# Moving search steps, choices and low halves of queries behind the down quarters of a SwiGLU, in a one-core decoder layer

## The chip, the cores and the metric

The kernel runs on one core of one Trainium2 chip. The metric is the device time of one execution in microseconds (us). The core's engines run their own instruction queues, each in order: TensorE (PE, matrix products), VectorE (DVE), ScalarE (ACT), GpSimd (POOL) and SyncE (SP, which here only starts transfers). They wait for each other through semaphores.

## The reference, cut to what matters

One layer of a hybrid decoder is computed for 1024 prompt tokens and 64 sample tokens (8 requests of 8 tokens with 4096 cached keys each): SwiGLU, a mixer (sparse attention and a short convolution), a second SwiGLU, a gated embedding and a last norm. The sparse attention scores the keys with a small indexer and keeps the best 256 of them:

```python
x = x + 0.5 * swiglu(rms_norm(x, g_ffn1), w1_gate, w1_up, w1_down)
mixed, state = mixer(rms_norm(x, g_mix) @ w_in)
x = x + mixed @ w_out
x = x + 0.5 * swiglu(rms_norm(x, g_ffn2), w2_gate, w2_up, w2_down)
...
score = jnp.einsum('bth,bthl->btl', w, jax.nn.relu(logits))
score = jnp.where(adm[None], score, -jnp.inf)
_, idx = lax.top_k(score, topk)
valid = idx <= qpos[None, :, None]
```

## The kernel before, in words

**Chunks and products.** The 1088 tokens lie in three chunks: chunks 0 and 1 of 288 tokens (together group 0, whose tiles are called `xa`, `ha`) and chunk 2 of 512 (group 1, `xb`, `hb`). Every float32 weight tile is split by ACT (`split`, L873) into a rounded part and by POOL (`split`, L799) into the remainder, and each product is three matmuls (`split_mm`, L1590 to L1592). A product of one weight tile with one chunk is issued in parts, the events `("p", ...)`: two parts in chunks 0 and 1, four in chunk 2. The down projection of a pair of hidden tiles is issued in quarters, the events `("d", ...)`: `down` on PE writes two output tiles into two alternating PSUM banks, and `add` on DVE (L1228) adds each to x. PE waits for the add before the previous one (`acc_done`), so a late add stops PE.

**The order.** `Plan.order` makes one list of events. Every engine walks the same list and issues its own share of each event, so the list is the order on all engines at once; no engine passes an instruction that waits. In `one_chunk` the quarters of a pair stand ahead of the four up parts of every second hidden tile: the last gate part and the first three up parts are each followed by a quarter. In `two_chunks` the quarters of chunk 0 and those of chunk 1 fill eight parts in a row; then eight parts have none.

**Weaving.** `weave(main, groups, first, last)` lays side work between the parts. Group number k goes behind part number `k * len(spots) // len(groups)`:

```python
    near = lambda i: False
    spots = [i for i, e in enumerate(main) if e[0] == "p" and not near(i)][first:last]
```

Two weaves carry the work that the change touches. **The first**, in the first SwiGLU of group 1 (`one_chunk(0)`), lays 135 groups on 112 places: the sample attention (steps `kq`, `ex`, `vt`, `vp`, nine for each pair of requests), the 32 steps of search A (`bt`), then the prompt attention of blocks 0 to 3 and the mixing. **The second**, in the second SwiGLU of group 0 (`two_chunks(1, ...)`), lays 118 groups on 153 places: the rest of search B1, search B2 and the prompt attention of blocks 4 to 7.

**The side work.** A search step `bt` finds one more bit of the 256th best score of 128 rows each in two blocks. For B1 and B2 DVE counts one block (`shared_bit`, L1295) while ACT counts the other (`signs`, L999), and DVE then sets the bit (`shared_choice`, L1329 to L1334), which needs ACT's count. `exact`, `room`, `ties` and `pick` settle the choice (`exact_level`, `places_left`, `number_ties` L1380 and L1382, `choose` L1388 to L1392). A prompt unit (block, head) is: `qk` on PE (`logits`, L1775 and L1776) into PSUM bank 5, its mask and maximum on DVE (L1484), the exponential on ACT (L1028), `ptr` on PE (`transposes`, L1789) with the copy by ACT (L1040), and `pv` on PE (L1807) with `attended` on DVE (L1523, L1525). There is one bank for the logits: each `qk` waits until DVE has read the one before (`smax_done`). `qb` and `ql` make the rounded part of the queries on ACT (`queries`, L1019) and the remainder on DVE (`queries`, L1504); the first `qk` of a half waits for `ql` (`q_ready`). Ahead of the first `ql` of either group DVE clears the query blocks with four memsets (L1501). A sample step `kq` (`sample_qk`, L1824 and L1829) uses bank 5 too and waits for DVE's reading of the step before (L1532).

**Behind a whole product.** After the last part of an up product, DVE multiplies the hidden tile (L1127), waits for ACT's rounding (L923) and takes the remainder (L1129), and only then comes to the side work that stands behind that part.

Of the kernel before, what the change touches and what calls it, by code (L numbers as in the profile page):

```python
# [5 lines left out]
f32, f32r, bf16, i32 = mybir.dt.float32, mybir.dt.float32r, mybir.dt.bfloat16, mybir.dt.int32  # L6
# [47 lines left out]
def group(b):  # L54
    return int(b > 3)


def lcol(b):

    return NS + 128 * b if b < 4 else 128 * (b - 4)  # L60
# [15 lines left out]
def qk_pieces(b):  # L76
    return even_pieces(128 * (b + 1), 512)


def page_groups(b):  # L80
    return [(o, min(4, b + 1 - o)) for o in range(0, b + 1, 4)]
# [10 lines left out]

def weave(main, groups, first=0, last=None):

    near = lambda i: False
    spots = [i for i, e in enumerate(main) if e[0] == "p" and not near(i)][first:last]
    at = {}
    for k, g in enumerate(groups):
        at.setdefault(spots[min(len(spots) - 1, k * len(spots) // max(len(groups), 1))], []).extend(g)
    out = []  # L100
    for i, e in enumerate(main):
        out.append(e)
        out += at.get(i, [])
    return out


class Plan:
# [86 lines left out]
    def prompt(self, blocks):  # L194

        units = [(b, r) for b in blocks for r in range(8)]
        groups = []
        for s in range(len(units) + 2):
            now, one = [units[i] if 0 <= i < len(units) else None for i in (s, s - 1)]
            qk = [("qk", *now, i) for i in range(len(qk_pieces(now[0])))] if now else []  # L200
            tr = [("ptr", *one, i) for i in range(len(page_groups(one[0])))] if one else []
            pv = [("pv", *units[i]) for i in (s - 3, s - 2)] if s > 2 and s % 2 else []
            if s == 0:
                groups += [[("qb", now[0], 0), ("qb", now[0], 1)], [("ql", now[0], 0), ("ql", now[0], 1)], []]
            elif now and now[1] == 4 and now[0] + 1 in blocks:
                groups += [[("qb", now[0] + 1, 0)], [("ql", now[0] + 1, 0)]]
            elif now and now[1] == 0:
                groups += [[("qb", now[0], 1)], [("ql", now[0], 1)]]
            for i in range(max(len(qk), len(tr), 1)):
                groups.append(qk[i:i + 1] + (pv if i == 0 else []) + tr[i:i + 1])  # L210
        return groups
# [174 lines left out]
    def n(self, kind, *key):  # L386

        return self.count[kind][key]

    def total(self, kind):  # L390
        return len(self.count.get(kind, ()))
# [51 lines left out]
def program(nc, t_in, t_out, x_spill, idx_flat, kv_flat):  # L443
    plan = Plan()
    events, products, n, total = plan.events, plan.products, plan.n, plan.total
    in_at = {(key[0], c): pn for pn, (kind, w, c, key) in enumerate(products) if kind == "in"}
    last_in = (in_at[N_IN - 1, 1], in_at[N_IN - 1, 2])
    ctx = ExitStack()
    with ctx:
        def at(name, shape, dt, offset):  # L450
            return nc.alloc_sbuf_tensor_at(name, shape, dt, offset=16512 + offset)

        def sem(name):
            return ctx.enter_context(nc.semaphore(name))
# [20 lines left out]
        mx2, cnt, reached, room = small[:, 24:28].rearrange("p (a b) -> p a b", b=2), small[:, 28:36], small[:, 36:38], small[:, 38:40]  # L475
# [65 lines left out]
        ties = [at("ties_a", [128, 512], fp16, XNA + 18176), at("ties_b", [128, 1024], fp16, XNB + 28928)]  # L541
# [7 lines left out]
        qb_lo = [[at(f"qb_lo{g}{s}", [128, 2, 2, 128], f32r, q_at[g] + 4096 * s + 2048) for s in range(2)] for g in range(2)]  # L549
# [44 lines left out]
        prod_done, silu_done, hmul_done, hhi_done, h_ready = sem("prod_done"), sem("silu_done"), sem("hmul_done"), sem("hhi_done"), sem("h_ready")  # L594
# [13 lines left out]
        v_t, v_copied, masks_ready = sem("v_t"), sem("v_copied"), sem("masks_ready")  # L608
        top_step, smask_ready = sem("top_step"), sem("smask_ready")
        s_cand_ready, s_signs_added, b_cand_ready, b_signs_added = sem("s_cand_ready"), sem("s_signs_added"), sem("b_cand_ready"), sem("b_signs_added")  # L610
        q_hi_done, q_ready, qs_step, qs_ready = sem("q_hi_done"), sem("q_ready"), sem("qs_step"), sem("qs_ready")
        qk_done, smax_done, max_step, nb_done, exp_done, ri_done, dg_done = sem("qk_done"), sem("smax_done"), sem("max_step"), sem("nb_done"), sem("exp_done"), sem("ri_done"), sem("dg_done")
        tr_done, pt_done, pv_done, inv_done, o_done = sem("tr_done"), sem("pt_done"), sem("pv_done"), sem("inv_done"), sem("o_done")
# [2 lines left out]
        s_tr, s_pt, s_pv, s_ov, s_sum = sem("s_tr"), sem("s_pt"), sem("s_pv"), sem("s_ov"), sem("s_sum")  # L616
# [170 lines left out]
        @block.gpsimd  # L787
        def _(pool):
            g_ = nc.gpsimd

            def begin():
                g_.memset(ones[:, :], 1.0)
                g_.memset(eps[:, :], 1e-6).then_inc(memset_done, 1)
                g_.memset(iqbd[:, :, :], 0.0).then_inc(prep_zero, 1)

            def split(l):
                slot, name = plan.items[l]
                pool.wait_ge(hi_done, l + 1)
                g_.tensor_tensor(lo[slot][:, :, :], raw[l % 2][:, :, :], hi[slot][:, :, :].bitcast(f32), ALU.subtract).then_inc(lo_done, 1)  # L799

            def scale(k, c, m):
                if k < 4 and m in POOL_LO:
                    g = GROUP[c]
                    pool.wait_ge(xn_hi_done, n("xn_hi", k, c, m))
                    g_.tensor_tensor(xn_lo[g][:, m, own(c)], xnf[g][:, m, own(c)], xn_hi[g][:, m, own(c)].bitcast(f32), ALU.subtract).then_inc(xn_pool, 1)

            def pad(kc):
                if kc == 0:
                    pool.wait_ge(xnf_done, n("scale", 1, 1, KT - 1))
                    g_.memset(S0[0:64, HALF:HW], NEG).then_inc(s0_pad, 1)  # L810

            def sample_queries():
                pool.wait_ge(prod_done, last_in[0] + 1)
                pool.wait_ge(rope_done, n("rope", T_V - 1, 0))
                g_.memset(qs[:, :, :], 0.0).then_inc(qs_step, 1)
                pool.wait_ge(qs_step, 1)
                for gg in range(4):
                    for h in range(2):
                        for b in range(2):
                            src = attn[0][64 * h:64 * h + 64, gg, 0:NS].rearrange("p (q b t) -> p q b t", b=2, t=DT)  # L820
                            last = g_.tensor_copy(qs[64 * h:64 * h + 64, :, 64 * b + 32 * h + 8 * gg:64 * b + 32 * h + 8 * gg + 8], src[:, :, b, :])
                last.then_inc(qs_ready, 1)
                pool.wait_ge(qs_ready, 1)

            def mix(g, j):
                pool.wait_ge(mix_hi, 8 * g + 2 * j + 2)
                g_.tensor_tensor(xn_lo[g][:, 4 + j, :], convf[g][:, j, :], xn_hi[g][:, 4 + j, :].bitcast(f32), ALU.subtract).then_inc(mixc_ready, 1)

            def embed(g):
                for kt in range(2):  # L830
                    pool.wait_ge(pe_hi_done, 2 * g + kt + 1)
                    last = g_.tensor_tensor(pe_lo[g][kt][:, :], pe_raw[g][kt][:, :], pe_hi[g][kt][:, :].bitcast(f32), ALU.subtract)
                last.then_inc(pe_ready, 1)

            does = {"begin": begin, "sp": split, "scale": scale, "sil": pad, "qs": sample_queries,
                    "mix": mix, "pe": embed}
            for e in events:
                if e[0] in does:
                    does[e[0]](*e[1:])
# [239 lines left out]
        def _(dve):  # L1079
            v = nc.vector  # L1080
# [414 lines left out]
            def queries(b, half):  # L1495
                g = group(b)
                dve.wait_ge(q_hi_done, n("qb", b, half))
                if b in (0, 4) and half == 0:
                    for s in range(2):
                        for h in range(2):  # L1500
                            v.memset(qb_lo[g][s][64 - 64 * h:128 - 64 * h, h, :, :].bitcast(f32), 0.0)  # L1501
                for h in range(2):
                    rows = slice(64 * h, 64 * h + 64)
                    last = v.tensor_tensor(qb_lo[g][half][rows, h, :, :], attn[g][rows, 2 * half:2 * half + 2, lcol(b):lcol(b) + 128],  # L1504
                                           qb_hi[g][half][rows, h, :, :].bitcast(f32), ALU.subtract)
                last.then_inc(q_ready, 1)
# [454 lines left out]
```

## Time and profile before

| | |
|---|---|
| median of three runs | 2514.05 us (2510.67 to 2518.96) |
| the profiled execution | 2514.1 us |
| its span, first to last instruction | 2512.3 us |
| PE busy | 94% |
| DVE, ACT, POOL busy | 48%, 44%, 36% |

The profile comes from one execution. Busy time is the union of an engine's instructions; a matmul's record overlaps the next one, so PE's durations are not its pace. A row of a timeline gives the start, the length, the engine, the line, the operation and, in brackets, the idle time ahead of it and what ended it.

### The profile page before, as it was taken

How to read it: one execution, taken by the hardware profiler on the slowest of the kernel's cores; microseconds unless marked ns; L12 is line 12 of the kernel's file. 1: busy time of each engine (PE TensorE's matmuls, PEld its weight loads, DVE VectorE, ACT ScalarE, POOL GpSimd, SP SyncE). 2: the span in 40 equal slices, each digit the busy share in tenths (PEclk: the TensorE clock that was granted, in tenths of full speed). 3: DMA queues.
4: the chain of work that ended last, by engine and by line, in shares of the span. 5: the costliest groups of instructions: out<-in, count | busy, mean ns of one | idle time of the engine just before them, and what ended most of it. 6: DMA issues, size and time to landing. Idle time of an engine off the chain costs nothing.

```text
span 2512.3 us, 39752 instructions
## 1 busy us (share of the span) xinstructions
PE 2373.0 (94%) x14790; PEld 2080.1 (83%) x14790; DVE 1216.6 (48%) x3033; ACT 1100.5 (44%) x1860; POOL 913.7 (36%) x449
## 2 busy tenths in 40 slices
PE   6999999989999999889999988899999999999998
PEld 6999999867886676667876988788999988888887
DVE  3232223534777776644556677674342423322344
ACT  4223222643553444456463546765652333322432
POOL 5334333413443222223443422223224545544441
PEclk9999999999999999889999999999999999999999
DMA  5333244564656765111421211112123222322222
GB/s 187 98 115 115 95 138 160 195 203 136 216 169 214 227 193 168 67 49 65 145 95 68 94 59 51 51 51 69 67 68 107 86 93 98 103 102 92 94 83 80
DMA packets 162243, 286.85 MB, mean 114 GB/s; under 512 B 16129, under 2 KB 102402, under 8 KB 157954
## 3 DMA queue, kind: packets, MB, share of 16 engines
q1 hardware_dynamic: 159360, 280.58, 33.8%
q10 hardware_dynamic: 2690, 3.72, 0.4%
q8 instruction: 118, 1.93, 0.3%
q14 instruction: 75, 0.61, 0.1%
HBM read 273.90 MB, written 52.29 MB: 130 GB/s over the span
## 4 chain that ended last, share of the span: by engine, by line
PE 74%; DVE 10%; ACT 6%; issue 4%; DMA 2%; POOL 2%; DVEq 1%; ACTq 0%; SPq 0%
PE ps L1590 22%; PE ps L1592 21%; PE ps L1591 21%; PE ps L1807 1%; PE ps L1858 1%; PE ps L1789 1%; PE ps L1829 1%; ACT w_hi L873 1%; DMA raw<-in_w_gu 1%; DVE ps L1127 1%; POOL d_lo L799 1%; PE ps L1725 1%; POOL w_lo L799 1%; ACT L918 1%; PE ps L1838 1%
## 5 line engine op out<-in xcount | busy, mean ns | idle before, releaser
L799 POOL TENSOR_TENSOR w_lo<-raw,w_hi 128x1024 fp32r<-128x1024 f32 x250 | 601.5, 2407 | 1039.2 <-ACT w_hi L873 1038.7
L1590 PE MATMUL ps<-xna_hi,w_hi 128*128 128x288 f32 x2000 | 602.7, 301 | 16.0 <-DVE xna_lo L1115 5.1
L1591 PE MATMUL ps<-xna_lo,w_hi 128*128 128x288 f32 x2000 | 594.4, 297 | 0.0
L1592 PE MATMUL ps<-xna_hi,w_lo 128*128 128x288 f32 x2000 | 594.3, 297 | 0.0
L1590 PEld LDWEIGHTS ps<-xna_hi,w_hi 128*128 128x128 f32 x2000 | 381.5, 191 | 29.2 <-issue 13.6
L1590 PE MATMUL ps<-xnb_hi,w_hi 128*128 128x512 f32 x1000 | 402.1, 402 | 0.0
L1592 PE MATMUL ps<-xnb_hi,w_lo 128*128 128x512 f32 x1000 | 392.9, 393 | 0.0
L1591 PE MATMUL ps<-xnb_lo,w_hi 128*128 128x512 f32 x1000 | 392.3, 392 | 0.0
L1591 PEld LDWEIGHTS ps<-xna_lo,w_hi 128*128 128x128 f32 x2000 | 381.3, 191 | 0.3
L1592 PEld LDWEIGHTS ps<-xna_hi,w_lo 128*128 128x128 f32 x2000 | 380.5, 190 | 0.0
L799 POOL TENSOR_TENSOR d_lo<-raw,d_hi 128x1024 fp32r<-128x1024 f32 x90 | 218.3, 2427 | 438.5 <-ACT d_hi L873 438.4
L873 ACT ACTIVATE w_hi<-raw 128x1024 fp32r<-128x1024 f32 x250 | 263.2, 1054 | 131.1 <-DMA raw<-in_w_gu 113.6
L1228 DVE SCALAR_TENSOR_TENSOR xa<-ps,xa 128x288 f32<-128x288 f32 x352 | 155.1, 454 | 184.5 <-PE ps L1592 183.6
L1590 PEld LDWEIGHTS ps<-xnb_hi,w_hi 128*128 128x128 f32 x1000 | 190.1, 190 | 51.0 <-issue 13.9
L1590 PE MATMUL ps<-ha_hi,d_hi 128*128 128x288 f32 x704 | 214.4, 305 | 18.1 <-DVE xa L1228 16.2
L1592 PEld LDWEIGHTS ps<-xnb_hi,w_lo 128*128 128x128 f32 x1000 | 189.4, 189 | 40.9
L1591 PEld LDWEIGHTS ps<-xnb_lo,w_hi 128*128 128x128 f32 x1000 | 189.9, 190 | 36.7
L1591 PE MATMUL ps<-ha_lo,d_hi 128*128 128x288 f32 x704 | 209.5, 298 | 0.0
L1592 PE MATMUL ps<-ha_hi,d_lo 128*128 128x288 f32 x704 | 209.5, 298 | 0.0
L1228 DVE SCALAR_TENSOR_TENSOR xb<-ps,xb 128x512 f32<-128x512 f32 x176 | 120.1, 690 | 171.7 <-PE ps L1592 170.5
L873 ACT ACTIVATE d_hi<-raw 128x1024 fp32r<-128x1024 f32 x90 | 94.8, 1054 | 175.8 <-PE ps L1592 167.5
L1590 PEld LDWEIGHTS ps<-ha_hi,d_hi 128*128 128x128 f32 x704 | 134.0, 190 | 22.8 <-DVE xa L1228 20.3
(313 smaller groups left out, 3482.8 us busy)
## 6 DMA issues: line engine op xcount, KB each, us to landing
raw<-in_w_gu SPq DMA_DIRECT2D x176, 512.0 KB, 3.5
raw<-in_w_d SPq DMA_DIRECT2D x88, 512.0 KB, 3.5
raw<-in_w_ring SPq DMA_DIRECT2D x74, 512.0 KB, 3.5
kv_flat<-in_vk_pages SPq DMA_DIRECT2D x256, 128.0 KB, 3.1
pages<-kv_flat SPq DMA_DIRECT2D x64, 512.0 KB, 5.4
idx_flat<-in_idx_pages SPq DMA_DIRECT2D x256, 32.0 KB, 2.3
idxp<-idx_flat SPq DMA_DIRECT2D x8, 1024.0 KB, 7.3
x_spill<-xa SPq DMA_DIRECT2D x4, 576.0 KB, 4.3
```

What stands on the lines that cost most here:

```text
L799: g_.tensor_tensor(lo[slot][:, :, :], raw[l % 2][:, :, :], hi[slot][:, :, :].bitcast(f32), ALU.subtract).then_inc(lo_done, 1)
L873: A(hi[slot][:, :, :], raw[l % 2][:, :, :], ACT.Copy).then_inc(hi_done, 1)
L918: A(silu[g][:, own(c)], z, ACT.Silu).then_inc(silu_done, 1)
L1127: v.tensor_tensor(z, silu[g][:, own(c)], z, ALU.mult).then_inc(hmul_done, 1)
L1228: v.scalar_tensor_tensor(out=x[g][:, m, own(c)], in0=ps[:, 3 + (i - 1) % 2, 0:CH[c][1]], scalar=0.5, in1=x[g][:, m, own(c)], op0=ALU.mult, ...
L1590: mm(out, shi, mhi, start=first, stop=False)
L1591: mm(out, shi, mlo, start=False, stop=False)
L1592: return mm(out, slo, mhi, start=False, stop=last)
L1725: mm(ps[:, 3 + q % 2, 0:k], iqT[g][p0:p0 + 64, h // 2, lcol(b):lcol(b) + 128], ikT[p0:p0 + 64, o:o + k], start=True, stop=True).then_inc(i ...
L1789: last = transpose(ps[:, 6, 128 * j:128 * j + 128], Sx[g][r % 2][:, 128 * (o + j):128 * (o + j) + 128], ident[:, 0, :])
L1807: mm(ps[rows, 7, c0:c0 + 128], V[:, j, rows], PT[g][h][:, j, :], start=j == 0, stop=j == b)
L1829: last = mm(ps[64 * b:64 * b + 64, 5, 0:k], qs[:, p, 64 * b:64 * b + 64], keys, start=False, stop=True, skip_group_check=True)
```

## The change

Among the product parts of a weave, the change calls those places quiet that no down quarter follows before the next part. A group that holds `bt`, `exact`, `room`, `ties`, `pick` or `ql` now looks, from its old place on, at five places and goes to the first quiet one; where none of the five is quiet it stays. A group moves whole, with the `qk`, `ptr`, `pv`, `kq`, `vp`, `qb` and the transfers `kl` and `vl` that it holds, and the groups behind it never stand ahead of it. The low halves of block 0 go to two places instead of one. The memsets of the query blocks go from DVE to POOL, which clears whole blocks, and DVE waits for them.

```diff
 def weave(main, groups, first=0, last=None):
-    near = lambda i: False
-    spots = [i for i, e in enumerate(main) if e[0] == "p" and not near(i)][first:last]
-    at = {}
+    places = [i for i, e in enumerate(main) if e[0] == "p"]
+    quiet = {i for i, after in zip(places, places[1:] + [len(main)]) if not any(e[0] == "d" for e in main[i + 1:after])}
+    spots = places[first:last]
+    at, done = {}, 0
     for k, g in enumerate(groups):
-        at.setdefault(spots[min(len(spots) - 1, k * len(spots) // max(len(groups), 1))], []).extend(g)
+        s = max(done, min(len(spots) - 1, k * len(spots) // max(len(groups), 1)))
+        if any(e[0] in ("bt", "exact", "room", "ties", "pick", "ql") for e in g):
+            s = next((t for t in range(s, min(s + 5, len(spots))) if spots[t] in quiet), s)
+        done = s
+        at.setdefault(spots[s], []).extend(g)
...
             if s == 0:
-                groups += [[("qb", now[0], 0), ("qb", now[0], 1)], [("ql", now[0], 0), ("ql", now[0], 1)], []]
+                groups += [[("qb", now[0], 0), ("qb", now[0], 1)], [("ql", now[0], 0)], [("ql", now[0], 1)]]
...
+            def blank_queries(b, half):
+                if b in (0, 4) and half == 0:
+                    g = group(b)
+                    if b == 0:
+                        pool.wait_ge(s_pv, total("vp"))
+                    pool.wait_ge(prod_done, last_in[g] + 1)
+                    for s in range(2):
+                        last = g_.memset(qb_lo[g][s][:, :, :, :].bitcast(f32), 0.0)
+                    last.then_inc(q_zero, 1)
...
                 dve.wait_ge(q_hi_done, n("qb", b, half))
-                if b in (0, 4) and half == 0:
-                    for s in range(2):
-                        for h in range(2):
-                            v.memset(qb_lo[g][s][64 - 64 * h:128 - 64 * h, h, :, :].bitcast(f32), 0.0)
+                dve.wait_ge(q_zero, g + 1)
```

Counted over the list of events, the rule moves 25 of the 135 groups of the first weave, to six places, and 18 of the 118 of the second, to six places. All twelve places stand behind the last part of an up product. With their old places behind the n-th part of the weave: in the first, 6 to 8 go to 9, 21 to 24 to 25, 38 to 40 to 41, 53 to 56 to 57 (sample steps with search A), 70 to 72 to 73 and 85 to 88 to 89 (prompt units of blocks 0 and 1); in the second, 18 to 20 go to 22, 35 to 37 to 38, 50, 51 and 53 to 54, 66 to 68 to 70, 82, 84 and 85 to 86, and 115 to 117 to 118.

## Rows read from the trace of the kernel before

**Rows 1.** The page, busy time, share of the span and instructions of each engine.

```profile
PE 2373.0 (94%) x14790; PEld 2080.1 (83%) x14790; DVE 1216.6 (48%) x3033; ACT 1100.5 (44%) x1860; POOL 913.7 (36%) x449
```

**Rows 2.** Waits of PE, whole span: us in total, times, longest us.

```profile
PE ps L1590 <- DVE xa L1228: 16.2, 15, 3.0
PE ps L1775 <- DVE small L1484: 15.4, 13, 3.2
...
PE ps L1590 <- DVE xb L1228: 5.7, 5, 2.2
```

**Rows 3.** Timeline of PE, five down quarters that waited for an add.

```profile
1043.85 0.50 PE L1590 MATMUL ps<-hb_hi,d_hi 128*128 128x512 f32 x1 [0.38 <-DVE xb L1228]
...
1479.04 0.61 PE L1590 MATMUL ps<-ha_hi,d_hi 128*128 128x288 f32 x1 [3.03 <-DVE xa L1228]
...
1499.52 0.61 PE L1590 MATMUL ps<-ha_hi,d_hi 128*128 128x288 f32 x1 [2.84 <-DVE xa L1228]
...
1551.72 0.41 PE L1590 MATMUL ps<-ha_hi,d_hi 128*128 128x288 f32 x1 [1.25 <-DVE xa L1228]
...
1673.15 0.40 PE L1590 MATMUL ps<-ha_hi,d_hi 128*128 128x288 f32 x1 [0.98 <-DVE xa L1228]
```

**Rows 4.** Stretches: length, busy PE, PEld, DVE, ACT, POOL, granted clock, DMA.

```profile
1436.50:1439.70 3.20, 3.20 (x27) 3.20 (x26) 0.92 (x2) 0.00 (x0) 0.00 (x0) 1.00 0.12 42
...
1402.80:1404.40 1.60, 1.60 (x14) 1.60 (x14) 0.72 (x2) 1.59 (x3) 1.60 (x1) 1.00 0.37 82
1439.70:1453.20 13.50, 13.02 (x98) 12.78 (x98) 8.45 (x28) 4.75 (x9) 2.27 (x1) 1.00 0.00 0
1456.50:1482.30 25.80, 21.00 (x146) 20.53 (x145) 20.47 (x68) 16.87 (x32) 12.00 (x5) 0.93 0.31 103
1478.90:1482.30 3.40, 3.26 (x13) 3.26 (x14) 2.81 (x8) 0.83 (x3) 0.00 (x0) 0.50 0.00 0
...
1544.80:1564.10 19.30, 18.05 (x149) 17.44 (x148) 13.04 (x44) 10.15 (x19) 2.41 (x1) 1.00 0.08 28
1666.00:1686.90 20.90, 19.33 (x157) 18.27 (x156) 16.88 (x36) 8.71 (x15) 3.59 (x1) 1.00 0.02 4
```

**Rows 5.** Timeline of DVE from 1547 us: hidden tile, search step, low half, maximum.

```profile
1547.00 0.46 DVE L1127 TENSOR_TENSOR ps<-silu_a,ps 128x288 f32<-128x288 f32 x1 [1.54 <-PE ps L1592]
1547.94 0.46 DVE L1129 TENSOR_TENSOR ha_lo<-ps,ha_hi 128x288 fp32r<-128x288 f32 x1 [0.48 <-ACT ha_hi L923]
1548.49 0.15 DVE L1329 TENSOR_SCALAR small_i<-small 128x1 int32<-128x1 f32 x1
...
1550.33 0.85 DVE L1504 TENSOR_TENSOR qb_lo<-attn_b,qb_hi 64x256 fp32r<-64x256 f32 x2
...
1553.96 0.49 DVE L1484 CUSTOM_DVE_ANT_0 Sx_b<-ps,score 128x320 f32<-128x320 f32 x1
```

**Rows 6.** Timeline of DVE, the ties and the choice of block 6.

```profile
1669.90 2.02 DVE L1382 TENSOR_TENSOR_SCAN ties_b<-equal_b 128x896 f16<-128x896 bf16 x1
...
1676.66 1.15 DVE L1390 SCALAR_TENSOR_TENSOR score<-score,small_i,ties_b 128x896 f32<-128x896 f32 x1
```

**Rows 7.** Timeline of DVE, two sample steps that follow each other without idle time.

```profile
859.60 0.69 DVE L1532 TENSOR_SCALAR_CACHE_REDUCE Sa<-ps 128x512 f32<-128x512 f32 x1 [0.17 <-issue]
...
863.19 0.69 DVE L1532 TENSOR_SCALAR_CACHE_REDUCE Sa<-ps 128x512 f32<-128x512 f32 x1 [0.17 <-issue]
```

**Rows 8.** Timelines of DVE and POOL: clearing, low halves, splits and memsets.

```profile
1018.23 1.36 DVE L1501 MEMSET qb_lo<- 64x256 f32 x4
...
1495.25 3.72 DVE L1504 TENSOR_TENSOR qb_lo<-attn_b,qb_hi 64x256 fp32r<-64x256 f32 x4
...
1015.23 2.40 POOL L799 TENSOR_TENSOR w_lo<-raw,w_hi 128x1024 fp32r<-128x1024 f32 x1 [1.43 <-ACT w_hi L873]
...
1496.22 2.47 POOL L799 TENSOR_TENSOR w_lo<-raw,w_hi 128x1024 fp32r<-128x1024 f32 x1 [20.32 <-ACT w_hi L873]
...
0.92 0.31 POOL L794 MEMSET iqbd<- 128x256 f32 x1
```

More of the change, by code:

```diff
@@ L610, in program @@
         s_cand_ready, s_signs_added, b_cand_ready, b_signs_added = sem("s_cand_ready"), sem("s_signs_added"), sem("b_cand_ready"), sem("b_signs_added")
+        q_zero = sem("q_zero")
         q_hi_done, q_ready, qs_step, qs_ready = sem("q_hi_done"), sem("q_ready"), sem("qs_step"), sem("qs_ready")
@@ L835, in _ @@
             does = {"begin": begin, "sp": split, "scale": scale, "sil": pad, "qs": sample_queries,
-                    "mix": mix, "pe": embed}
+                    "qb": blank_queries, "mix": mix, "pe": embed}
             for e in events:
```

## The prediction

> **What bounds the kernel now.** I read the shares of the engines first [rows 1]: PE is busy 94% of the span, no other engine over half. So work on DVE, ACT or POOL costs time only where PE waits for it, and the list of PE's waits came next [rows 2]. Waits for the adds of down quarters, the ones that the change is about, come to 16.2 us for `xa` and 5.7 us for `xb`, 21.9 us in 20 waits. The other line is as large: PE waits 15.4 us for the maximum of a prompt unit, because the one PSUM bank for logits makes each `qk` wait until DVE has read the one before. Then the timeline of PE [rows 3], to see which quarters wait. The longest, 3.03 us, stands behind `exact` and `room`, which the change leaves where they are. A moved group stands ahead of only five waits: 0.48 us in the stretch 1439.7 to 1453.2 (PE is busy 13.02 of 13.50 there [rows 4]), and 2.84, 1.25, 0.98 and 0.38 us [rows 3]. These 5.9 us are all that can be saved directly.
>
> Next, the windows of single places [rows 4]. At a place with a quarter PE needs 3.20 us and DVE has 0.92 us of work of its own; at a quiet one PE needs 1.60 us and DVE had 0.72. So a down place gives DVE 2.28 us for side work, a quiet one 0.9 to 1.6. The change takes side work from the roomy places to the tight ones, and in bunches of three to five groups. The stretch of down quarters 1439.7 to 1453.2 has DVE busy 8.45 of 13.50 us; the quiet stretch behind it, 1456.5 to 1482.3, has 20.47 of 25.80, the rest being steps of a chain that wait for ACT's counts, and it is where PE loses its 3.03 us.
>
> **Part by part.** Two unit costs. Behind the last part of an up product DVE comes to the side work 1.5 us after that part's end: multiply at 1547.00, wait for ACT, remainder, step at 1548.49 [rows 5]. All twelve bunches start behind such a part. A search step takes 1.55 us from its start to the end of its count of 1.15 (1548.49 to 1550.41), with what follows 1.9 us; with the shorter count of B1 it is spaced 1.82 us (estimate: 0.88 in place of 1.15, plus ACT's late count). A low half takes 0.85 us, a maximum 0.49 [rows 5], ties 2.02 for the scan, about 2.9 with the rest, a choice 2.4 to 3.1 of which 1.15 is one row [rows 6].
>
> *Second weave.* (a) Place 22: three B1 steps stand ahead of one that is there already, at the head of the saturated chain [rows 4]. The chain is late by 3 x 1.82 = 5.5 us, and so is the quarter that waits at its end [rows 3]; the 0.48 goes: **+5.0**. (b) Place 38: `pick` 2.4, `bt0` 1.45 and both low halves 1.7 stand behind 1.5 us of hidden work, and the first `qk` waits for the low halves: 7.05 us, where it did not wait before. The 2.84 goes: **+4.2**. (c) Place 54: first `qk` after 1.5 + 1.9 + 0.85 = 4.25 us; each further one waits for the maximum before it, behind one step and one maximum: 6.65, then 9.05. With the last products PE leaves at about 11.4, of which some 4.3 is its own work on three units; the wait of 1.25, all that the stretch 1544.8 to 1564.1 has idle (18.05 of 19.30) [rows 4], goes: **+5.8**. (d) Place 70, three steps with three units ahead of a fourth, no low half: maxima at 3.9, 6.3 and 8.7, out at 9.8 against 5.9 of PE's own work and 0.4 idle before: **+3.5**. (e) Place 86: ties 2.9, choice 3.1, ties 3.2 with four units: maxima at 4.9, 8.1, 11.9, out at 13.0 against 5.9 own and 1.57 idle before (19.33 of 20.90 [rows 4]): **+5.5**. (f) Place 118: a low half and two units: 1.5 + 0.85, then half a microsecond: **+2.7**. Sum +26.7.
>
> *First weave.* Prompt units: at place 73 a low half, `pick` and two units join two units, at 89 a low half and four units join `qb`. Hidden work of 512 columns takes about 2.0 us, a chained unit 1.6 (both estimates, from 288 columns and from the maximum with its two matmuls). At 73 that is 2.0 + 0.85 + 2.4, a maximum of 0.5 and three units, 10.55 us against some 7.0 of PE's own work; the 0.38 goes [rows 3]. At 89 it is 2.85 and four units, 9.25 against 5.9. Together 3.2 + 3.4, **+7** (bounds +2, where later waits on the bank shrink as much, to +12). Sample steps with search A: DVE needs 3.59 us for one step, two of which follow each other without idle time [rows 7]; PE needs about 2.5 (estimate from its matmuls). Four bunches of two or three steps: DVE falls behind by about 1.1 us a step, and the next `kq` waits for the bank. Part of it is caught up in the quiet places behind: **+5** (bounds 0 to +10; the middle, as no row shows such a bunch). The key and value loads move with their steps, keep their lead counted in steps, and pass weight loads in SP's queue; the split that those feed waited 20.32 us on POOL in another stretch [rows 8], so I cost this at nothing; without that reserve a weight tile would be late by up to one step, 3.6 us.
>
> *Clearing.* DVE loses 1.36 us of memsets per group [rows 8]. In group 1 POOL's two memsets queue behind the split of 1015.23 to 1017.63; at 0.31 us for 256 columns, half a microsecond each for 512 (estimate), they are done near 1018.6, where DVE came to its own memsets at 1018.23. DVE then waits some 0.4 us and saves the rest: **-1**. In group 0 they run early in idle POOL time; the saving lies in (b). The four low halves there took 3.72 us where two take 0.85 [rows 5, 8], with POOL's split of 1496.22 to 1498.69 beside them. That POOL work can stretch a DVE instruction with two SBUF inputs is also what the Trainium skill says ("GPSIMD Engine Reference", 1. Specifications); the trace agrees, and by that rule POOL's two memsets could hold DVE for up to 1 us and the sum would be 2553.
>
> *Clock.* After the 3.03 us wait the granted clock is 0.50 from 1478.9 to 1482.3 [rows 4], the 1.2 GHz level: a quarter took 3.25 us instead of 1.6, so such a stretch costs about 1.65. One can go with a wait that goes, as at (b), and the longer waits in (c), (e) and at 89 can each bring one. I take **0**, bounds -5 (three go) to +10 (six come). The Trainium skill ("TensorE: Matmul & The Clock Gate", HAM oscillation) says that gaps in PE's work bring the slow clock back; by it each of the three longer waits would bring one such stretch, 3 x 1.65 = 5 us, and the sum would be 2557. The row, slow behind a wait of 3.03 us, agrees.
>
> Sum: 26.7 + 7 + 5 - 1 + 0 = +37.7. The profiled execution took 2514.1 us and the median is 2514.05, so both give **2552**.
>
> **The rivals.** *Given back.* The 15.4 us for maxima [rows 2] stand in the same stretches; if DVE, with less to do at the down places, arrives at each bunch early, and if later units find the bank free, half of every wait above is returned: 2514 + 19 = 2533. For it: PE does gain 2.3 us of DVE room at each of the emptied places. Against it: the bunch's own chain starts with the part's end, not with DVE's arrival.
>
> *Other side: faster.* The adds decide. The 5.9 us go, with two half-clock stretches (3.3) and both memsets (2.7), and DVE keeps pace in the bunches: 2502. The place to look is place 38 and place 54: it comes to this if DVE has the low half ready when PE comes to the first `qk` behind the up part; by the unit costs [rows 5] it misses that by 4.25 us at place 54 and by 7.05 at 38.
>
> *It does little.* Of the eight places in a row with quarters only the last four reach a quiet place within five; 43 of 253 groups move in the two weaves. If PE's waits of the bunches are the ones it would have had anyway, the time is 2514 within 0.3% (7.5 us, about what a measurement of this kernel can tell from no change).
>
> **How the numbers follow.** Forecast 0.6, given back 0.2, no difference 0.1, faster 0.1. The forecast's own bounds: the first weave and the clock at their lower ends give 2552 - 5 - 5 - 5 = 2537, at their upper ends 2552 + 5 + 5 + 10 = 2572. The range from 2508 to 2574 takes in the case given back and the one without a difference, and leaves out the fast one and the tails. Forecast and given back are both slower by over 0.3%: 0.8; same 0.1; faster 0.1.
>
> **What the changed profile would show.** Right: the waits of down quarters after place 38 and at 1551 gone; in their place waits of PE at `qk` (L1775), on `q_ready` and on the maximum (L1484), behind the parts at places 38, 54, 70 and 86, of 2 to 7 us; DVE busy without idle for some 8 to 15 us behind these parts and hardly at all in the four places ahead; the 3.03 us at `room` still there, and the quarter ahead of it later by 5 us; DVE's memsets gone. The line for maxima grows from 15.4 to over 30 us while that for `xa` falls to about 11. It is wrong if that line does not grow, or if the adds' line falls by more than 6 us and the span follows it; the sample bunches are mis-sized if the stretch 800 to 1010 is not longer by 0 to 10 us.

## The result, and the profile after

The changed kernel takes 2556.43 us (median of 4 runs, 2554.39 to 2558.87) against 2514.93 us of the kernel before: a ratio of 1.0171, 95% interval 1.0153 to 1.0189. The profiled execution has a span of 2555.8 us against 2512.3, so 43.5 us are what has to be found (the medians differ by 41.5).

The page after, busy time by engine, answers to [rows 1]:

```profile
PE 2380.6 (93%) x14790; PEld 2085.1 (82%) x14790; DVE 1213.6 (47%) x3025; ACT 1098.6 (43%) x1858; POOL 913.5 (36%) x453
```

PE issues the same 14790 instructions, yet is busy 7.6 us longer: its clock must have been lower somewhere. The other 36 us are waits. Waits of PE after, whole span (us in total, times, longest), against [rows 2]:

```profile
PE ps L1788 <- DVE small L1500: 36.9, 18, 6.0
...
PE ps L1603 <- DVE xa L1244: 13.4, 12, 3.5
...
PE ps L1788 <- DVE qb_lo L1517: 7.2, 2, 6.1
...
PE ps L1603 <- DVE xb L1244: 5.3, 4, 2.2
```

The waits for adds fall from 21.9 to 18.7 us, so the change does what it sets out to do: of the waits of [rows 3], those of 0.38, 2.84, 1.25 and 0.98 us are gone. But the wait of a unit's `qk` for the maximum before it (L1788, L1775 before) grows from 15.4 to 36.9 us, and the wait for the low half (L1517) from 1.5 to 7.2. The quarters behind `exact` and `room`, where PE waited 1.78 us and the 3.03 us of [rows 3], wait 3.53 and 2.51. Timeline of PE after, these two and the waits at four of the twelve places (start, length, line and, in brackets, idle time and what ended it):

```profile
1123.45 0.48 PE L1788 MATMUL ps<-kT,qb_hi 128*128 128x384 f32 x1 [3.03 <-DVE small L1500]
...
1489.29 0.61 PE L1603 MATMUL ps<-ha_hi,d_hi 128*128 128x288 f32 x1 [3.53 <-DVE xa L1244]
1496.61 0.40 PE L1603 MATMUL ps<-ha_hi,d_hi 128*128 128x288 f32 x1 [2.51 <-DVE xa L1244]
1522.15 0.64 PE L1788 MATMUL ps<-kT,qb_hi 128*128 128x320 f32 x1 [6.15 <-DVE qb_lo L1517]
...
1583.79 0.64 PE L1788 MATMUL ps<-kT,qb_hi 128*128 128x320 f32 x1 [6.03 <-DVE small L1500]
...
1586.29 0.64 PE L1788 MATMUL ps<-kT,qb_hi 128*128 128x320 f32 x1 [0.97 <-DVE small L1500]
...
1718.15 0.69 PE L1788 MATMUL ps<-kT,qb_hi 128*128 128x384 f32 x1 [4.20 <-DVE small L1500]
1721.89 0.69 PE L1788 MATMUL ps<-kT,qb_hi 128*128 128x384 f32 x1 [1.94 <-DVE small L1500]
```

They stand at place 89 of the first weave, behind `exact` and `room`, and at 38, at 54 (two) and at 86 (two) of the second. What DVE does meanwhile is seen at place 54, where the part ends at about 1577.0, just ahead of DVE's multiply. Timeline of DVE after:

```profile
1577.14 0.46 DVE L1143 TENSOR_TENSOR ps<-silu_a,ps 128x288 f32<-128x288 f32 x1 [1.21 <-PE ps L1605]
1578.08 0.46 DVE L1145 TENSOR_TENSOR ha_lo<-ps,ha_hi 128x288 fp32r<-128x288 f32 x1 [0.48 <-ACT ha_hi L939]
1578.63 0.15 DVE L1345 TENSOR_SCALAR small_i<-small 128x1 int32<-128x1 f32 x1
...
1579.39 1.15 DVE L1311 TENSOR_SCALAR_CACHE_REDUCE hits<-score,small_i 128x896 bf16<-128x896 f32 x1
...
1580.46 0.85 DVE L1517 TENSOR_TENSOR qb_lo<-attn_b,qb_hi 64x256 fp32r<-64x256 f32 x2
...
1582.17 1.15 DVE L1311 TENSOR_SCALAR_CACHE_REDUCE hits<-score,small_i 128x896 bf16<-128x896 f32 x1
...
1583.24 0.48 DVE L1500 CUSTOM_DVE_ANT_0 Sx_b<-ps,score 128x320 f32<-128x320 f32 x1
```

Hidden tile, a step, a low half, a step, and only then the maximum for which PE waits: 1583.24 + 0.48 is 6.7 us behind the part. Now the windows after (length, busy PE, PEld, DVE, ACT, POOL, granted clock, DMA): the interval from the part at place 50 to the part at place 66, the bunch at 54, the stretch at the low clock within it, the bunch at place 89, and, in the first weave, from place 66 to 70, where the query blocks are cleared.

```profile
1562.49:1630.35 67.86, 52.20 (x381) 48.98 (x379) 41.23 (x135) 41.99 (x73) 14.44 (x6) 0.90 0.15 47
1573.50:1591.60 18.10, 9.76 (x66) 8.15 (x65) 11.41 (x41) 8.40 (x15) 1.12 (x1) 0.72 0.09 30
1581.10:1591.30 10.20, 5.20 (x30) 3.83 (x31) 7.07 (x29) 6.75 (x12) 0.00 (x0) 0.50 0.01 2
...
1123.00:1131.00 8.00, 6.04 (x32) 4.28 (x34) 3.54 (x17) 4.57 (x13) 0.00 (x0) 0.55 0.18 66
...
1021.29:1037.97 16.68, 12.67 (x56) 9.52 (x55) 10.56 (x35) 9.87 (x25) 3.53 (x4) 0.90 0.19 64
```

The first and the last of these before:

```profile
1544.80:1604.53 59.73, 50.19 (x380) 47.46 (x379) 40.89 (x135) 42.03 (x73) 14.48 (x6) 0.97 0.15 54
...
1017.50:1037.57 20.07, 14.97 (x57) 11.20 (x55) 11.55 (x39) 11.33 (x27) 2.48 (x2) 0.74 0.15 53
```

The interval from 50 to 66 is 8.13 us longer. DVE's, ACT's and POOL's busy times are the same to 0.4 us; PE is idle 15.66 us in place of 9.54 (+6.1) and busy 2.0 us longer with the same matmuls, at a granted clock of 0.90 in place of 0.97. For 10.2 us, from within the wait of 6.03 on, it was 0.50, the 1.2 GHz level.

The same subtraction for all twelve places. Places 9 to 89 are those of the first weave, 22 to 118 those of the second. Each interval runs from the start of the product part at the first emptied place to that at the first emptied place of the next bunch; the row of the four sample places ends at place 66, and 89 and 118 run to the last place of their weave. Idle is the sum of the idle times ahead of PE's instructions, busy the rest. All in us, as differences after minus before:

| place | groups moved | predicted | measured | PE idle | PE busy |
|---|---|---|---|---|---|
| 9, 25, 41, 57 | 17 | +5 | +4.0 | +4.6 | -0.5 |
| 73 | 3 | +3.2 | +3.7 | +3.3 | +0.4 |
| 89 | 5 | +3.4 | +7.0 | +2.9 | +4.1 |
| 22 | 3 | +5.0 | +4.0 | +3.8 | +0.2 |
| 38 | 3 | +4.2 | +1.6 | +4.0 | -2.4 |
| 54 | 3 | +5.8 | +8.1 | +6.1 | +2.0 |
| 70 | 3 | +3.5 | +6.6 | +3.8 | +2.8 |
| 86 | 3 | +5.5 | +7.2 | +5.0 | +2.2 |
| 118 | 3 | +2.7 | +4.0 | +2.2 | +1.8 |
| sum | | +38.3 | +46.2 | +35.7 | +10.6 |

Between place 66 and place 70 of the first weave the kernel gains 3.4 us: PE is idle 4.0 us in place of 5.1 and busy 2.3 us less with the same matmuls, at 0.90 in place of 0.74 of the clock. The rest of the span adds 0.7. 46.2 - 3.4 + 0.7 = 43.5.

Two rows come about another way than a late add or maximum. At place 22 the two quarters behind the chain wait only 1.2 us longer (6.04 against 4.81). The rest stands ahead of a product part and of the quarter before these two. Timeline of PE after:

```profile
1477.42 0.41 PE L1603 MATMUL ps<-xna_hi,w_hi 128*128 128x288 f32 x1 [1.63 <-ACT silu_a L934]
...
1482.34 0.40 PE L1603 MATMUL ps<-ha_hi,d_hi 128*128 128x288 f32 x1 [1.44 <-POOL d_lo L805]
```

By its timeline ACT counts in each moved step too, waits 0.79 us for DVE's bit before a count, and comes late to the gate's activation and to the rounding that POOL's remainder waits for. At the sample places, waits of PE after from 805 to 1021 us:

```profile
PE ps L1837 <- DVE Sa L1545: 2.7, 6, 1.2
...
PE ps L1851 <- ACT Sa L1063: 1.4, 2, 0.7
```

Of the 4.6 us of idle time more, 2.7 are `kq` waiting for DVE's reading of the bank; 1.4 are the transposes behind it, which wait for ACT's exponential. Neither wait was there before.

### The profile page after: what moved, and what is told of

Its sections match the earlier page's. It is cut to its first block, busy times and chain, and to the rows that moved or that the text cites. A ratio compares the mean times of both kernels' runs of the same rounds, so it can differ in the third digit from the quotient of the medians.

```text
span 2555.8 us, 39763 instructions
## 1 busy us (share of the span) xinstructions
PE 2380.6 (93%) x14790; PEld 2085.1 (82%) x14790; DVE 1213.6 (47%) x3025; ACT 1098.6 (43%) x1858; POOL 913.5 (36%) x453
## 4 chain that ended last, share of the span: by engine, by line
PE 72%; DVE 11%; ACT 6%; issue 5%; DMA 2%; DVEq 2%; POOL 1%; ACTq 0%; SPq 0%
PE ps L1603 22%; PE ps L1605 21%; PE ps L1604 21%; PE ps L1820 2%; PE ps L1802 1%; ACT w_hi L889 1%; DVE hits L1311 1%; PE ps L1842 1%; PE ps L1871 1%; DVE ps L1143 1%; DMA raw<-in_w_gu 1%; ACT L934 1%; PE ps L1738 1%; PE ps L1751 1%; DMA idxp<-idx_flat 1%
## 5 line engine op out<-in xcount | busy, mean ns | idle before, releaser
L1603 PE MATMUL ps<-ha_hi,d_hi 128*128 128x288 f32 x704 | 211.8, 301 | 16.6 <-DVE xa L1244 13.4
L1603 PE MATMUL ps<-hb_hi,d_hi 128*128 128x512 f32 x352 | 140.0, 398 | 10.9 <-POOL w_lo L805 5.6
```

Of the source, the lines that this page charges most:

```text
L1603: mm(out, shi, mhi, start=first, stop=False)
```

## The experiments

My theory: the move costs, the clearing saves; a bunch costs because each `qk` stands behind a step and the maximum before it. Rivals: DVE's room alone (work taken from roomy places, however it is laid), the one bank alone (stacked units, whatever stands between them), the clearing as part of the loss, and the adds as what decides. The runs came in four sets, in which the kernel before has medians of 2513.8 to 2516.2 us; the clearing alone was timed in the first set only, so a difference from it in a later set is good to some 2 us.

**The two halves of the change.** First the clearing by GpSimd and the split of block 0's low halves alone, with `weave` as before:

```diff
-    places = [i for i, e in enumerate(main) if e[0] == "p"]
...
+    near = lambda i: False
+    spots = [i for i, e in enumerate(main) if e[0] == "p" and not near(i)][first:last]
```

> Only the clearing by GpSimd and the split of block 0's low halves; every group at its old place. My theory (the bunches cost, the clearing saves 1.36 us of DVE per query group): 2514 - 1.4 - 1.4 = about 2511, so no difference beyond 0.3% (2507 to 2516), and the wait for the low half in front of block 0 (1.5 us) gone. Rival (the clearing on GpSimd holds DVE up and is part of the loss): 2518 or more, DVE waiting for it over 1 us.

Measured: 2509.65 us, ratio 0.9981 (0.9969 to 0.9993). It gains 5.5 us, twice the 2.8 that I had, and PE's wait for the low half is 1.0 us in place of 1.5, shorter and not gone. In its profile the interval from place 66 to 70 is 4.8 us shorter than before, 0.9 of it in idle time and 3.9 in PE's busy time, at the full clock; place 38 gains 4.7. Places 22 and 70 of the second weave lose 2.2 and 1.4, and this execution's span is only 2.4 us shorter, so where the 5.5 us of the medians come from is shown only in part. Its waits of PE, the base for what follows:

```profile
PE ps L1783 <- DVE small L1495: 16.3, 12, 3.2
...
PE ps L1598 <- DVE xa L1239: 14.9, 15, 4.0
```

The other half, the rule in `weave` on the kernel before:

```diff
+        if any(e[0] in ("bt", "exact", "room", "ties", "pick", "ql") for e in g):
+            s = next((t for t in range(s, min(s + 5, len(spots))) if spots[t] in quiet), s)
```

> Only the move of the groups; DVE clears as before. My theory: the whole loss and the 1.4 to 2.8 us that the clearing saved: 2557 to 2560. Rival (the clearing is part of the loss): under 2552.

Measured: 2563.82 us, ratio 1.0199 (1.0179 to 1.0219), 4 us above the range. The loss is the move's alone: 47 to 49 us, counted on either base; the clearing takes back 5 to 7. This kernel, in which DVE clears as before, tells what the clearing does between place 66 and 70. Window of that interval:

```profile
1020.08:1037.93 17.85, 12.48 (x57) 9.41 (x55) 11.38 (x39) 9.86 (x25) 2.40 (x2) 0.90 0.17 60
```

PE is idle 5.4 us here, as before, but the clock is higher than before all the same, and its busy time shorter by 2.5 us. So the clearing is worth 1 us of idle time there, and the clock falls there by more or less from kernel to kernel, with the clearing or without.

**Steps alone, units alone.** In these two a moved group is cut in two. First only its search steps, ties and choices move:

```diff
-        if any(e[0] in ("bt", "exact", "room", "ties", "pick", "ql") for e in g):
+        steps = [e for e in g if e[0] in ("bt", "exact", "room", "ties", "pick")]
+        at.setdefault(spots[s], []).extend(e for e in g if e not in steps)
+        if steps:
...
-        at.setdefault(spots[s], []).extend(g)
+            at.setdefault(spots[s], []).extend(steps)
```

> The rule moves the search steps, exact, room, ties and pick alone; the units, sample steps and low halves of their groups stay where they were. Theory of the chain (PE pays for each qk that stands behind a moved step and behind the maximum before it): the sample places, 73 and 89 cost almost nothing (under 2 us together), 54 and 70 some 3 to 5 us each in place of 7 and 6, 86 about 5 in place of 8, place 22 the same 3.6: 2528 to 2540. Rival of DVE's room (it is only DVE's work that is taken from the roomy places, whatever stands with it): 2550 or more. Rival of the bank (only stacked units cost): under 2521.

Measured: 2542.38 us, ratio 1.0108 (1.0087 to 1.0130), so 32.7 us above the clearing alone, between the chain's range and that of DVE's room. By intervals against the clearing alone, places 73, 89 and 118 cost 0.9, 0 and 0, as expected, and 86 costs 4.0; 54 and 70 cost 1.7 and 2.9, less than expected, and 38, with `pick` and the steps, 7.0. What I missed are the sample places: 13.0 us in place of under 2, where the whole move costs 4. I read it so: the sample step stays at the down place and its search step joins others at a quiet one; PE's work no longer moves along, and DVE, which [rows 7] show without idle time between two steps, has that much more to do while PE needs the next reading. Of the 9.0 us of idle time more, 5.3 are `kq` waiting for that reading. Then the counterpart, units, sample steps and low halves without the steps:

```diff
+        for e in g:
+            stays = e[0] in ("bt", "exact", "room", "ties", "pick")
+            at.setdefault(spots[old if stays else s], []).append(e)
```

> The counterpart of the run with the steps alone: units, sample steps and low halves of the moved groups go to the quiet places, search steps, ties and choices stay. Against 2509.7 of the clearing alone. If the two parts of the move add up (47 in all, 33 for the steps alone): 14 us, 2524. If a stacked unit is late by its own round trip (bank, maximum, exponential, transposes) with no step in the chain at all: place 89 costs 6.6, 118 3.3, 73 about 2 as in the change, and 54, 70, 86 some 3 each: 2526 to 2536, the sum of both parts above the whole. If units cost only behind steps: under 2518, with 89 and 118 the only places that cost.

Measured: 2534.78 us, ratio 1.0082 (1.0061 to 1.0103): 25.1 us above the clearing alone, in the range of the round trip. Places 89 and 118, with nothing but units and a low half, cost 7.1 and 4.5; 54 and 86 cost 5.1 and 5.3, 70 2.2. So a stacked unit pays without any step in the chain. PE's long waits at 89 and 118 are for maxima; how much of them is the low half of 0.85 us, which stands ahead on DVE, no run tells. The two halves come to 58 us where the whole costs 47; the excess lies in the sample places (13.0 + 4.2 against 4.1). In the prompt places 54, 70 and 86 they come to 21.2 against 20.8 of the whole (both against the clearing alone): there the two costs add in sum, though not place by place (6.7, 5.1 and 9.3 against 8.5, 5.1 and 7.2).

Waits of PE in the two kernels, steps alone first:

```profile
PE ps L1791 <- DVE small L1503: 28.8, 11, 5.7
...
PE ps L1606 <- DVE xa L1247: 16.4, 15, 3.5
```

```profile
PE ps L1791 <- DVE small L1503: 22.8, 15, 3.0
...
PE ps L1606 <- DVE xa L1247: 16.1, 16, 3.9
```

Either way the wait for maxima grows (16.3 us with the clearing alone), and that for the adds is no shorter: only the move of whole groups shortened it (13.4).

**The order in a bunch.** In each place that a moved group reached, units first and steps last. The first unit of block 4 is masked ahead of the settled choice of that block here.

```diff
+    for i in bunch:
+        at[i].sort(key=lambda e: e[0] in ("bt", "exact", "room", "ties", "pick"))
```

> As the change, but in each place that a moved group reached, all units, sample steps and low halves stand ahead of the search steps, ties and choices. Theory of the chain: PE passes the stacked units at 1 to 1.5 us each, and pays for the steps only at the unit after next: places 54, 70 and 86 cost 3 to 5 us each in place of 7, 6 and 8; 2535 to 2547. Rival of the bank (stacking itself costs, steps between do not): within 4 us of the change, 2552 to 2560. Rival of DVE's room: the same.

Measured: 2573.51 us, ratio 1.0236 (1.0215 to 1.0256). No theory had this: it is slower than the change by 17 us. Places 54, 70 and 86 cost 11.6, 9.2 and 10.7 in place of 8.5, 5.1 and 7.2; the sample places and 38 cost more too, 7.7 and 8.4 in place of 4.1 and 6.3. Waits of PE in it:

```profile
PE ps L1793 <- DVE small L1505: 48.4, 18, 9.2
```

I read this so, though no run splits it further: steps between units are partly covered by the units' own round trip; behind all units they come on top, ahead of the maxima of the next place. That steps between units are what lengthens a bunch was thus only half the cause: of the two orders it is the cheaper.

**How many groups, and which places.** The rule with a look one place ahead:

```diff
-            s = next((t for t in range(s, min(s + 5, len(spots))) if spots[t] in quiet), s)
+            s = next((t for t in range(s, min(s + 2, len(spots))) if spots[t] in quiet), s)
```

> The rule looks one place ahead only, so that 11 groups move, each by one place, in place of 43. The move alone cost 49 us over the kernel before and 47 over the one with the clearing alone (2509.7). Theory of proportion (each moved group costs its chain): 47 x 11 / 43 = 12, so 2522 (2518 to 2526). Theory of cover (one more unit or step in a place is still covered by the product parts around it; only what stands in a row of three or more is not): 2508 to 2514.

Measured: 2515.3 us, ratio 1.0008 (0.9996 to 1.0021), 5.6 us above the clearing alone. In the list of events this rule moves 5 groups and not the 11 of the expectation, and in proportion 5 would cost 46.8 x 5 / 43 = 5.4 us. So the time fits the theory of proportion, where the expectation made it fall between the two. By places it is uneven: the two single sample steps cost nothing, a step with a low half at place 38 costs 2.9, a step with a unit at 54 costs 5.1 and at 86 1.3. Cover by the product parts around does not hold for a single unit with its step either. Then the rule turned round, to places that a down quarter follows:

```diff
-            s = next((t for t in range(s, min(s + 5, len(spots))) if spots[t] in quiet), s)
+            s = next((t for t in range(s, min(s + 5, len(spots))) if spots[t] not in quiet), s)
```

> The rule turned round: the same groups, looking at five places, go to the first place that a down quarter does follow; with the clearing by GpSimd. It moves 37 groups to nine places in bunches as large as the change's, out of quiet places. If the bunches cost (PE has no product part between a unit and the next, whatever the place): 47 x 37 / 43 = 40 less what the roomier stretch gives back, 2525 to 2550. If the kind of place decides (quiet places have too little room, down places enough): 2512 or less.

Measured: 2526.22 us, ratio 1.0050 (1.0030 to 1.0070), 16.6 us above the clearing alone, in the lower part of the first range. In the list of events it moves 38 groups to ten places, one more of each than the expectation has. Waits of PE in this kernel:

```profile
PE ps L1788 <- DVE small L1500: 26.9, 14, 5.0
...
PE ps L1603 <- DVE xa L1244: 19.4, 14, 5.9
```

Bunches cost at either kind of place, but 0.44 us a group here (16.6 / 38) against 1.09 at the quiet ones (46.8 / 43): per group the down places take under half of what the quiet ones do. The groups are not the same ones (11 prompt units among them here, 16 in the change), so this suggests, and does not show, that the room of DVE holds a part beside the bunching.

**Work that a step holds.** Both searches count 64 keys of a row in place of 640 to 1024, with constants in the comparisons, first with `weave` as before, then with the rule:

```diff
-                count(hits_of(name, j), SEARCH[name][:1], cand[:, :].bitcast(f32), ALU.is_ge)
+                b = SEARCH[name][0]
+                v.tensor_scalar(hits_of(name, j)[b][:, 0:64], sc(b)[:, 0:64], cand[:, 0:1].bitcast(f32), None, ALU.is_ge, ALU.add,
+                                accum_out=reached[:, 0:1])
```

> The kernel with the clearing by GpSimd alone (2509.7), its searches B1 and B2 counting 64 keys of each row in place of 640 to 1024, on DVE and ACT, with the comparisons of the counts set to constants, so that the choice of the keys is left out; a step falls from 1.9 to about 1.0 us on DVE. It is the base for the next run. Waits for adds and maxima fall by about a third: 2498 (2490 to 2507).

> The same short searches with the change's move of the groups. If steps in the chain are what stacked units cost behind (places 22, 38, 54 and 70, three steps of 0.9 us less each): the move costs 47 - 10 = 37 over the run before (32 to 41). If only the units' own round trips cost (bank, maximum, exponential): 45 or more, as with the long searches. If steps are all of it there: under 28.

Measured: 2479.76 and 2530.49 us. The first gains 30 us, far more than expected: wait for `xa` 3.9 us in place of 14.9, for maxima 11.3 in place of 16.3. The move then costs 50.7 us, no less than with long steps, as the theory of the units' own round trips had it. At place 54 the waits did shrink as a chain with steps in it must, from 6.03 and 0.97 us to 4.30 and 0.10. Timeline of PE, short steps with the move:

```profile
1567.08 0.64 PE L1790 MATMUL ps<-kT,qb_hi 128*128 128x320 f32 x1 [4.30 <-DVE small L1502]
```

The steps' length is paid in both orders: without the move the short steps save 8.7, 5.0, 6.7 and 7.8 us in the intervals of places 22, 38, 54 and 70, 28 of the 30 us, so there, too, the search chain is what PE waits for. That the length of the steps in a bunch makes the difference falls; that a bunch costs stands.

**By time.** The opposite of bunching, with the clearing kept: a down place counts as two places, so that side work is laid by PE's time.

```diff
+    timed = [i for i in spots for r in range(1 if i in quiet else 2)] if any(e[0] == "bt" for g in groups for e in g) else spots
...
+        at.setdefault(timed[min(len(timed) - 1, k * len(timed) // max(len(groups), 1))], []).extend(g)
```

> Other direction, with the clearing by GpSimd: in the two weaves a place with a down quarter counts twice and a quiet one once, so that side work is laid by PE's time; nothing is bunched. Theory (DVE's room is in the down places, and the quiet places are where its chain holds PE): PE's waits for maxima fall from 16 to about 8 us, for adds rise by up to 5: 2498 to 2508, below 2509.7 of the clearing alone. Rival (the adds decide, side work at down places stops PE): 2518 or more, with the waits for adds over 30 us.

Measured: 2502.61 us, ratio 0.9956 (0.9944 to 0.9969), as expected. Waits of PE in it: for maxima less (12.7 us where I had 8, against 16.3), and for adds not more.

```profile
PE ps L1785 <- DVE small L1497: 12.7, 12, 4.5
PE ps L1600 <- DVE xa L1241: 11.1, 13, 3.7
```

That is the plainest sign against the idea of the change: with more side work at the down places, the adds are late by less (14.9 us with the clearing alone). As I read it, the chain that holds them up is the one of the quiet places [rows 4, 1456.5 to 1482.3]. Then only in the second weave, the condition being `e[:2] == ("bt", "B2")`:

> Places by PE's time in the second weave alone, the first as before, with the clearing by GpSimd. By the trace of the run with both weaves so laid, the first lost 6 us and the second won 9 to 12: 2497 (2493 to 2502), below both kernels and below 2502.6. If the places of the first weave gained there too and the loss lies elsewhere: 2503 or more.

Measured: 2501.46 us, ratio 0.9949 (0.9935 to 0.9962): faster than both kernels, at the upper end of the expected range, and not to be told from the run with both weaves so laid: the 6 us that the first weave was to give back are not seen. And with three in place of two for a down place:

> The second weave by time as before, a down place counting three times a quiet one in place of twice. If the room of a place in DVE time sets the best share (2.28 us against 0.9 to 1.6, so about 2 to 1): no gain, 2500 to 2508. If the waits for the unit chain in quiet places are still the larger part: 2490 to 2498.

Measured: 2510.9 us, ratio 0.9977 (0.9967 to 0.9988). No gain, as the first theory said, and more lost than it allowed: PE waits 22.4 us for maxima.

## Why the prediction came out as it did

It said 2552 us and slower; measured were 2556.4. The profile's 43.5 us stand against 37.7 by its sum: idle time 35.9 against 37.7, and the clock 7.6 against 0. The terms of waits were right in size, not all of them by the way that was forecast; the clock's was not.

**What held.** The adds' waits of [rows 3] that stood behind moved groups went, and were small; bunches behind up parts made PE wait for DVE's chain, at the twelve places that were named; the waits for maxima went over 30 us. In PE's idle time the table has +35.7 us against 38.3 predicted, place by place within 1.2 us. The clearing, predicted at -1, took 1.1 us of PE's idle time between places 66 and 70. The check of a single chain is place 54: maxima at 6.65 and 9.05 us behind the part were worked out, and PE's two `qk` run 6.8 and 9.3 us behind it.

**Right in size, partly by luck.** The +5 of the sample places was the middle of a range of 0 to 10 that no row bounded; of the 4.6 us of idle time 2.7 are the forecast wait of `kq`. At place 22 the +5.0 was to be the lateness of the quarter at the end of the chain; the quarters took 1.2 us of it, and ACT's lateness ahead of two other instructions 3.1. In the working itself a step's 1.55 us to the end of its count are 1.92 by the two times beside it (the sum used 1.9), and the terms of place 118 make 2.85 where the sum has 2.7.

**The clock term failed.** It was taken as 0, with bounds of -5 to +10. Over the whole span PE's busy time grew by 7.6 us, inside the bounds, and that is more than the 5.8 us that the sum fell short. In the intervals of the table it grew by 10.6, past the top of the bounds, and between places 66 and 70 of the first weave it shrank by 2.3. I had counted one slow stretch for each wait of 3 us and let those that vanish pay for them. But in the bunch at 54 the clock is at 0.50 for 10.2 us, not for one quarter as in [rows 4], since one wait follows another; and 89, priced at 3.4, lost 4.1 us in busy time alone, its four units running at 0.55 of the clock from 1123 to 1131 us, behind a wait of 3.03. The Trainium skill ("TensorE: Matmul & The Clock Gate", HAM oscillation) has gaps in PE's work bring the slow clock back; the trace agrees, with 0.50 and 0.55 behind the waits of 6.03 and 3.03, and by the rule the prediction made the term +5. The share of the clock in the loss is read from PE's busy time; it wasn't tried by itself.

**Single steps that missed.** At place 54 the first `qk` was to wait 4.25 us for the low half; it did not wait at all, since that low half belongs to block 5 and the unit to block 4, and the time came out in the wait for the next maximum. The line for `xa` was to fall to about 11 and fell to 13.4: the quarters around `exact` and `room` wait 6.0 us in place of 4.8, behind a longer chain, and the 3.03 that was to stay is 2.51, with 3.53 ahead of it. At 38 the wait for the low halves was 6.15 us where 7.05 was worked out, and of the gain of 4.7 us that the clearing alone has at this place only the 2.84 was in the sum: the move there costs 6.3 us on the base of the clearing, and 1.6 net. DVE's chain at 22 was charged at three full steps, +5.0; it was +4.0.

**The rivals.** *Given back* falls: PE's idle time at the places is that of the forecast, not half of it. *Faster* falls at the place that it named: at 38 PE came 6 us ahead of the low half. *It does little* falls; its time is that of the rule that looks one place ahead, which moves 5 groups.

What the prediction did not see in full is why a stacked unit costs: not the steps ahead of it alone, but also that no product part stands between it and the next one. Units with their sample steps and low halves cost 25 us without any step, and steps put behind the units cost more than between them.

## What to carry to other kernels

A wait at a resource tells where time is lost, not which work to move: price the place that the work goes to, with what else is on its chain, before the wait that it leaves. Here work with a round trip between engines was cheapest where independent work of the bounding engine lay between two trips; laying side work by that engine's time, not by the count of its steps, was worth some 7 us, and bunching the same work cost 47. And where a change lengthens or shortens waits of TensorE, compare its busy time for the same matmuls: by that measure the clock took 7.6 of the 43.5 us here.

## What the runs showed of the hardware

A copy of 64x32 elements on DVE takes 0.18 us, but three of the sixteen, which started while POOL was at work, took 1.41 to 2.41 us and ended within 0.05 us of POOL's split. The line of the kernel before for this copy, with shortest, median and longest in ns:

```profile
L1568 DVE COPY attn_a<-turned x16: 173/179/2412, 854.3 to 1018.1; 64x32 f32<-64x32 f32 x16
```

With the clearing alone, the four copies ahead of block 0's queries, on DVE, and beside them a split and the two new memsets, on POOL:

```profile
1015.45 3.83 DVE L1576 COPY attn_a<-turned 64x32 f32<-64x32 f32 x4
```

```profile
1015.34 2.41 POOL L800 TENSOR_TENSOR w_lo<-raw,w_hi 128x1024 fp32r<-128x1024 f32 x1 [1.35 <-ACT w_hi L884]
1017.67 1.01 POOL L833 MEMSET qb_lo<- 128x512 f32 x2
```

The four took 2.98 us before, beside the split alone, and 3.83 now: three of them at 0.18 leave the first at 3.3 us, from 1015.45 to about the end of the second memset, 1018.68. So POOL's memsets held DVE by 0.85 us, inside the bound of 1 us that the prediction set by the Trainium skill ("GPSIMD Engine Reference", 1. Specifications). That page names DVE instructions in a two-port performance mode or with two SBUF inputs; the copy has one input, and in which mode it runs no run here shows. Clearing moved to an idle engine is thus not free where that engine shares with the one relieved: of the 1.36 us saved on DVE, 0.85 were given back there.
